# Gather rings of six slots instead of eight, with every sixth V row of the first tile added by VectorE

### What is the reference?

```python
def peer_ffn(hn, w_peer_q, sub_keys1, sub_keys2, expert_u, expert_v):
    q = (t @ w_peer_q).reshape(T, PEER_HEADS, 2, PEER_HALF)
    s1 = jnp.einsum('thd,hkd->thk', q[:, :, 0], sub_keys1)
    s2 = jnp.einsum('thd,hkd->thk', q[:, :, 1], sub_keys2)
    ...                                   # top 16 of 16 x 16 sums for each token and head
    def block(args):
        xt, e, g = args
        act = jax.nn.gelu(jnp.einsum('nkd,nd->nk', expert_u[e], xt), approximate=False)
        return jnp.einsum('nk,nkd->nd', g * act, expert_v[e])
```

### Which lines change?

- Both rings have six slots. U rows lie in block 0 (four slots) and the first half of block 1, V rows in block 4 (four) and the second half of block 1.
- Block 5 is no longer part of a ring. It takes the second half of `w_peer_q` once and keeps it for both tiles, so that this half is loaded once instead of twice (2 MB less). Its load for tile 0 waits until the last projection is made.
- For the 21 rows of tile 0 with r % 6 == 5, VectorE multiplies the V row by its weight and adds it to the residual `h`; ScalarE makes no diagonal matrix and TensorE no product for those rows. Each is put into VectorE's program right behind the next row's dot product. Tile 1 has all its rows on TensorE.
- GpSimd's first gather waits for half of the query products and for the first head's indices; the wait for all scores stands ahead of row 4.
- Ahead of the second block, the two halves of `w_out2` are loaded in the other order, and the wait for all V rows stands ahead of the second of them.

```diff
--- before.py
+++ after.py
@@ -27,7 +27,7 @@
 NSUB = P // SUB
 
 HEADS, NKEYS, TOPK = 8, 128, 16
-RING = 8
+RING = 6
 UNITS = REAL * HEADS
 ALL_ROWS = UNITS * TOPK
 TILE_ROWS = HEADS * TOPK
@@ -67,6 +67,19 @@
 SECOND_PACE = 5
 SECOND_EARLY = 2
 OUT_FROM, PQ_FROM, PQ_PACE = 59, 98, 3
+
+
+VECTOR_SLOT = 5
+
+
+def by_vector(r):
+
+    return r % RING == VECTOR_SLOT and r < TILE_ROWS
+
+
+def rows_before(r, vector):
+
+    return sum(by_vector(x) == vector for x in range(r))
 
 
 def woven(r):
@@ -252,8 +265,8 @@
 
         mixn_of = [at(8, [D]), at(42, [D])]
         sq_of = [at(4, [2, 512]), at(59, [2, 512])]
-        mixT_of = [late(5, 2, [KD, P]), at(63, [KD, P])]
-        hn2T_of = [late(5, 3, [KD, P]), at(12, [KD, P])]
+        mixT_of = [late(1, 2, [KD, P]), at(63, [KD, P])]
+        hn2T_of = [late(1, 3, [KD, P]), at(12, [KD, P])]
         qpT_of = [late(1, 0, [HEADS, P]), at(24.5, [HEADS, P])]
         keyT_of = [late(1, 1, [HEADS, NKEYS]), at(42, [HEADS, NKEYS])]
         hn2_of = [at(54, [D]), at(30, [D])]
@@ -284,8 +297,8 @@
         iota16 = small2[:, 192:208]
         gla_ss = small2[:, 0:8].rearrange("p (t a) -> p t a", t=2)
         gla_rr = small2[:, 8:16].rearrange("p (t a) -> p t a", t=2)
-        uring = [blk((0, 1)[s // 4], [4, D])[:, s % 4, :] for s in range(RING)]
-        vring = [blk((4, 5)[s // 4], [4, D])[:, s % 4, :] for s in range(RING)]
+        uring = [blk(s // 4, [4, D])[:, s % 4, :] for s in range(RING)]
+        vring = [blk((4, 1)[s // 4], [4, D])[:, s % 4 + s // 4 * 2, :] for s in range(RING)]
 
 
         hM2 = at(0, [D])
@@ -416,14 +429,13 @@
             sp_q.dma_start(blk(3, [KD, W_COLS]), block_of(w_out, W_COLS)).then_inc(S("w_out_loaded1"), 16)
             sp_q.wait_ge(S("proj_made"), STEP_END[4])
             sp_q.dma_start(blk(0, [KD, W_COLS]), block_of(w_peer_q, 0)).then_inc(S("w_pq_loaded"), 16)
-            sp_q.dma_start(blk(4, [KD, W_COLS]), block_of(w_peer_q, W_COLS)).then_inc(S("w_pq_loaded"), 16)
             sp_q.wait_ge(S("proj_made"), len(PJ))
+            sp_q.dma_start(blk(5, [KD, W_COLS]), block_of(w_peer_q, W_COLS)).then_inc(S("w_pq_loaded"), 16)
             sp_q.dma_start(keyT_of[0], keys).then_inc(S("keys_loaded"), 16)
 
 
             sp_q.wait_ge(S("mix_made"), 2)
-            for i in range(2):
-                sp_q.dma_start(blk(2 + i, [KD, W_COLS]), block_of(w_peer_q, i * W_COLS)).then_inc(S("w_pq_loaded"), 16)
+            sp_q.dma_start(blk(2, [KD, W_COLS]), block_of(w_peer_q, 0)).then_inc(S("w_pq_loaded"), 16)
             sp_q.dma_start(keyT_of[1], keys).then_inc(S("keys_loaded"), 16)
             sp_q.wait_ge(S("score_ready"), UNITS)
             sp_q.dma_start(hM2[0:META, :], meta2).then_inc(S("h2_loaded"), 16)
@@ -434,8 +446,9 @@
                 .then_inc(S("w_in2_loaded"), 16)
 
             sp_q.wait_ge(S("dot_ready"), ALL_ROWS)
+            sp_q.dma_start(blk(0, [KD, W_COLS]), block_of(w_out2, 0)).then_inc(S("w_out2_loaded"), 16)
+            sp_q.wait_ge(S("row_used"), rows_before(ALL_ROWS, False))
             sp_q.dma_start(blk(1, [KD, W_COLS]), block_of(w_out2, W_COLS)).then_inc(S("w_out2_loaded"), 16)
-            sp_q.dma_start(blk(0, [KD, W_COLS]), block_of(w_out2, 0)).then_inc(S("w_out2_loaded"), 16)
 
             w1v = w_ff1.rearrange("(k p) n -> p k n", p=P)
             w2v = w_ff2.rearrange("(g c p) n -> p g c n", p=P, c=FF_GROUP)
@@ -448,7 +461,6 @@
                 sp_q.dma_start(blk(FF_AT[s] + 1, [FF_GROUP, D]), w2v[:, bass.ds(g, 1), :, :].rearrange("p g c n -> p (g c) n"))\
                     .then_inc(S(f"w_ff2_loaded{s}"), 16)
 
-            sp_q.wait_ge(S("row_used"), ALL_ROWS)
             load_ff1(0, 0)
             sp_q.wait_ge(S("proj2_made"), len(PJ2))
             load_ff1(1, 1)
@@ -524,16 +536,21 @@
                     in_offset=bass.IndirectOffsetOnAxis(ap=uidx[:, u % 3, k:k + 1], axis=0),
                 ).then_inc(S(f"u_row{r % RING}"), 16)
                 if r >= RING:
-                    pool.wait_ge(S("row_used"), r + 1 - RING)
+                    if by_vector(r - RING):
+                        pool.wait_ge(S("row_added"), rows_before(r - RING + 1, True))
+                    else:
+                        pool.wait_ge(S("row_used"), rows_before(r - RING + 1, False))
                 nc.gpsimd.indirect_dma_start(
                     out=vring[r % RING], out_offset=None, in_=expert_v,
                     in_offset=bass.IndirectOffsetOnAxis(ap=uidx[:, u % 3, k:k + 1], axis=0),
                 ).then_inc(S(f"v_row{r % RING}"), 16)
 
-            pool.wait_ge(S("score_ready"), HEADS)
+            pool.wait_ge(S("pq_made"), HEADS // 2)
             for u in range(UNITS):
                 pool.wait_ge(S("uidx_ready"), u + 1)
                 for k in range(TOPK):
+                    if (u, k) == (0, 4):
+                        pool.wait_ge(S("score_ready"), HEADS)
                     gather(u, k)
 
 
@@ -770,11 +787,16 @@
                 r, p = u * TOPK + k, u % 2
                 act.wait_ge(S("dot_ready"), r + 1)
                 link(nc.scalar.activation(ggel[:, p, k:k + 1], dots[:, p, k:k + 1], ACT.Gelu))
-                link(nc.scalar.activation(gw[:, p, k:k + 1], ggel[:, p, k:k + 1], ACT.Copy, scale=gate[:, u % 3, k:k + 1]))
-                if r >= DIAGS:
-
-                    act.wait_ge(S("row_used"), r + 1 - DIAGS)
-                nc.scalar.activation(diag_of[u // HEADS][:, r % DIAGS, :], ident[:, :], ACT.Copy, scale=gw[:, p, k:k + 1])\
+                weight = nc.scalar.activation(gw[:, p, k:k + 1], ggel[:, p, k:k + 1], ACT.Copy, scale=gate[:, u % 3, k:k + 1])
+                if by_vector(r):
+                    weight.then_inc(S("weight_ready"), 1)
+                    return
+                link(weight)
+                n = rows_before(r, False)
+                if n >= DIAGS:
+
+                    act.wait_ge(S("row_used"), n + 1 - DIAGS)
+                nc.scalar.activation(diag_of[u // HEADS][:, n % DIAGS, :], ident[:, :], ACT.Copy, scale=gw[:, p, k:k + 1])\
                     .then_inc(S("diag_ready"), 1)
 
             def second_mixing(r):
@@ -1328,8 +1350,21 @@
                     out=uring[r % RING], in0=uring[r % RING], scalar=1.0, in1=dot_banks(u // HEADS)[:, :],
                     op0=ALU.mult, op1=ALU.mult, accum_out=dots[:, u % 2, k:k + 1]).then_inc(S("dot_ready"), 1)
 
+            def add_row(r):
+
+                u, k = divmod(r, TOPK)
+                n = rows_before(r, True)
+                dve.wait_ge(S(f"v_row{r % RING}"), (r // RING + 1) * 16)
+                dve.wait_ge(S("weight_ready"), n + 1)
+                if n:
+                    dve.wait_ge(S("row_added"), n)
+                nc.vector.scalar_tensor_tensor(
+                    out=h[:, 0, :], in0=vring[r % RING], scalar=gw[:, u % 2, k:k + 1], in1=h[:, 0, :],
+                    op0=ALU.mult, op1=ALU.add).then_inc(S("row_added"), 1)
+
             def add_experts(t):
-                dve.wait_ge(S("row_used"), TILE_ROWS * (t + 1))
+                dve.wait_ge(S("row_used"), rows_before(TILE_ROWS * (t + 1), False))
+                dve.wait_ge(S("row_added"), rows_before(TILE_ROWS * (t + 1), True))
                 nc.vector.tensor_tensor(h[:, t, :], h[:, t, :], pairs[t][:, :], ALU.add).then_inc(S("y_added"), 1)
 
             def final_norm(t):
@@ -1400,6 +1435,8 @@
             for u in range(UNITS):
                 for k in range(TOPK):
                     dot(u, k)
+                    if u * TOPK + k >= 1 and by_vector(u * TOPK + k - 1):
+                        add_row(u * TOPK + k - 1)
                     second_mixing(u * TOPK + k)
                     if u in (0, HEADS - 1):
                         route_step(u + 1 + k // 8, 2 * (k % 8))
@@ -1812,10 +1849,10 @@
             def queries(t, c, ks=range(KD)):
                 if c == 0 and 0 in ks:
                     pe.wait_ge(S("hn2T_ready"), 2 * t + 2)
-                    pe.wait_ge(S("w_pq_loaded"), 32 * t + 32)
+                    pe.wait_ge(S("w_pq_loaded"), 16 * t + 32)
                 if c >= 2:
                     pe.wait_ge(S("qpT_ready"), t * HEADS + c - 1)
-                b = (0, 4)[c // 4] if t == 0 else 2 + c // 4
+                b = 5 if c >= 4 else 2 * t
                 for k in ks:
                     ins = nc.tensor.matmul(ps(c % 2)[:, 0:P], w_slice(b, (c % 4) * P, P)[:, k, :], hn2T_of[t][:, k, :],
                                            start=(k == 0), stop=(k == KD - 1))
@@ -1901,14 +1938,15 @@
                     ins.then_inc(S(made), 1)
 
             for r in range(ALL_ROWS):
-                t = r // TILE_ROWS
-                pe.wait_ge(S("diag_ready"), r + 1)
-                pe.wait_ge(S(f"v_row{r % RING}"), (r // RING + 1) * 16)
-                for half in range(2):
-                    ins = nc.tensor.matmul(pairs[t][:, 512 * half:512 * half + 512], diag_of[t][:, r % DIAGS, :],
-                                           vring[r % RING][:, 512 * half:512 * half + 512],
```

(11 more changed lines are left out.)

### Where does the old version spend its time?

How to read it: one execution, slowest core, us unless ns; L and a number is a source line. 1 busy time by engine, 2 the same in 40 slices (tenths; PEclk the granted TensorE clock), 3 DMA queues, 4 the chain that set the end, 5 groups by cost and what they waited for, 6 DMA issues and landing times.

```text
span 1219.6 us, 12981 instructions
## 1 busy us (share of the span) xinstructions
PE 1044.0 (86%) x4248; PEld 642.1 (53%) x4248; DVE 692.4 (57%) x1558; ACT 542.9 (45%) x1333; POOL 503.1 (41%) x555
## 2 busy tenths in 40 slices
PE   4989998799988967997667788898986887999996
PEld 4777757344433322552223244443536745998995
DVE  6342224687786655477457766665444654744743
ACT  5333333588554433354246434445332722634542
POOL 1000100777777776777457777776750000000000
PEclk9988798799999998999899999999998987999999
DMA  9421400999999999999999999999985310455420
GB/s 354 173 82 39 168 18 1 349 409 410 408 407 409 409 405 406 409 409 401 403 408 410 409 409 409 409 409 409 406 314 207 138 37 34 150 195 207 175 102 34
DMA packets 106430, 345.77 MB, mean 284 GB/s; under 512 B 10128, under 2 KB 10144, under 8 KB 106240
## 3 DMA queue, kind: packets, MB, share of 16 engines
q0 software_dynamic: 73856, 268.73, 55.5%
q1 hardware_dynamic: 32512, 76.27, 17.1%
HBM read 343.92 MB, written 1.05 MB: 283 GB/s over the span
## 4 chain that ended last, share of the span: by engine, by line
PE 46%; DMA 24%; POOL 11%; ACT 6%; DVE 6%; issue 5%; SPq 0%; DVEq 0%; POOLq 0%
DMA wblk<-in_expert_u,small 23%; PE banks L1668 12%; PE banks L1908 10%; PE banks L1653 8%; PE banks L2043 8%; POOL wblk L528 6%; POOL wblk L522 5%; PE banks L2000 2%; PE banks L1820 2%; DVE wblk L1327 2%; PE banks L1897 1%; PE banks L1803 1%; DMA wblk<-in_w_in 1%; ACT area L777 1%; ACT L772 1%
## 5 line engine op out<-in xcount | busy, mean ns | idle before, releaser
L1908 PE MATMUL banks<-wblk,area 128*128 128x512 f32 x1024 | 510.8, 629 | 108.3 <-ACT area L777 96.4
L1327 DVE SCALAR_TENSOR_TENSOR wblk<-wblk,banks 128x1024 f32<-128x1024 f32 x256 | 312.3, 1220 | 237.7 <-DMA wblk<-in_expert_u,small 237.2
L1908 PEld LDWEIGHTS banks<-wblk,area 128*128 128x128 f32 x1024 | 182.0, 194 | 352.1 <-ACT area L777 194.2
L528 POOL DMA_INDIRECT wblk<-in_expert_v,small x256 | 244.3, 954 | 122.4 <-PE banks L1908 67.3
L522 POOL DMA_INDIRECT wblk<-in_expert_u,small x256 | 241.4, 943 | 121.9 <-issue 70.5
L772 ACT ACTIVATE small<-small 128x1 f32<-128x1 f32 x256 | 51.6, 201 | 327.1 <-DVE wblk L1327 326.5
L777 ACT ACTIVATE area<-ident,small 128x128 f32<-128x128 f32 x256 | 102.9, 402 | 10.4 <-PE banks L1908 2.1
L2043 PE MATMUL banks<-area_r 128*128 128x256 f32 x512 | 95.0, 288 | 2.2 <-DVE area_r L1558 2.2
L1668 PE MATMUL banks<-wblk_r,area_r 128*128 128x512 f32 x384 | 87.8, 389 | 0.0
L2043 PEld LDWEIGHTS banks<-area_r 128*128 128x128 f32 x512 | 82.3, 197 | 2.8 <-DVE area_r L1558 2.6
L1668 PEld LDWEIGHTS banks<-wblk_r,area_r 128*128 128x128 f32 x384 | 71.8, 188 | 14.7
(11 more groups left out here) (290 smaller groups left out, 1220.6 us busy)
## 6 DMA issues: line engine op xcount, KB each, us to landing
wblk<-in_w_ff SPq DMA_DIRECT2D x16, 2048.0 KB, 8.3
wblk<-in_w_in SPq DMA_DIRECT2D x8, 2048.0 KB, 12.6
wblk<-in_w_out SPq DMA_DIRECT2D x4, 2048.0 KB, 8.2
wblk<-in_w_peer_q SPq DMA_DIRECT2D x4, 2048.0 KB, 16.4
wblk<-in_expert_u,small POOLq DMA_INDIRECT x256, 15.7
wblk<-in_expert_v,small POOLq DMA_INDIRECT x256, 15.6
area<-in_w_in SPq DMA_DIRECT2D x1, 3072.0 KB, 51.6
row<-in_rows SPq DMA_DIRECT2D x1, 2564.0 KB, 20.4
```

The costliest lines, as they stand in the source:

```text
L528: nc.gpsimd.indirect_dma_start(out=vring[r % RING], out_offset=None, in_=expert_v, in_offset=bass.IndirectOffsetOnAxis(ap=uidx[:, u % 3, k ...
L1327: nc.vector.scalar_tensor_tensor(out=uring[r % RING], in0=uring[r % RING], scalar=1.0, in1=dot_banks(u // HEADS)[:, :], op0=ALU.mult, op1= ...
L1908: ins = nc.tensor.matmul(pairs[t][:, 512 * half:512 * half + 512], diag_of[t][:, r % DIAGS, :], vring[r % RING][:, 512 * half:512 * half + ...
```

### How long did it take before?

| what | value |
|---|---|
| time, median of 3 | 1222.47 us |
| profiled execution | 1221.3 us, span 1219.6 us |
| TensorE busy | 1044.0 us (86%) |
| VectorE busy | 692.4 us (57%) |
| ScalarE busy | 542.9 us (45%) |
| GpSimd busy | 503.1 us (41%) |
| indirect gathers | 268.73 MB |
| direct loads and stores | 76.27 MB |
| a U gather, from issue to landing | 15.7 us (median of 256) |
| mean clock granted to TensorE | 0.943 of full speed |

### What was predicted before the run?

The prediction took DMA bandwidth to bound the gathers: 1222.5 us - 9.6 us (earlier start 4.5, fewer bytes 5.1) + 2.5 us for bubbles = 1215.4 us, 8 times in 10 between 1206 and 1229 us.

### Did it help?

The kernel now needs 0.67% less time.

The changed kernel took 1211.77 us (median of 9 runs, 1209.41 to 1214.60), the kernel before 1220.54 us (median of 9, 1217.37 to 1224.85). The ratio is 0.9933 with a 95% interval of 0.9918 to 0.9948, which is a gain of 6.3 to 10.0 us; at the medians it is 8.8 us. The profiled executions had spans of 1212.9 and 1219.6 us, 6.7 us apart.

The account below looks back on a forecast made before the run.

Parts of the forecast that it names:

- the gathers are bound by DMA: From first to last gather, DMA engines are full at 407 to 408 GB/s; a row's two gathers cost 2.57 us.
- Forecast for that load: Inside the full gather stretch, one 2.1 MB load falls away; at 408 GB/s this gains 5.1 us.
- The earlier start: First gather, held by all heads' scores until 213.9 us, can begin near 209.4 us, worth 4.5 us.
- six slots running dry: In the gathers, a slot comes round in 15.4 us instead of 20.6; 2.5 us allowed for bubbles.
- the engine without slack: In tile 0 TensorE is busy 20.0 of 20 us, and its V rows hold GpSimd for 67.3 us.
- The relief: In tile 0, 21 rows moved to VectorE take 4 x 0.63 us each off TensorE, so it can keep pace.
- VectorE would wait for ScalarE's weight at each sixth row: At the 21 moved rows of tile 0, VectorE is held behind ScalarE each time.
- the path to a slower kernel: VectorE's hold passes to the dots, six slots run dry: 25 us of bubbles, 1238 us; chance of slower 0.20.
- the reordered loads behind the gathers: Behind the gathers, the loads in changed order are off the path; no gain was counted for them.
- The sum: Whole kernel: 9.6 us gained from start and load, 2.5 us lost to bubbles, 1222.5 us to 1215.4 us.

### Why was the prediction right, and where it was not?

The main cause of the gain: the gathers of the 256 steps ("rows", one U row and one V row for each of 128 tokens) are bound by DMA, and the change starts them earlier and takes 2.1 MB out of them. With GpSimd's wait for all scores and the second load of the query weights both put back, and everything else of the change kept, the kernel took 1225.4 us, no faster than the 1220.5 us before; the changed kernel took 1211.8 us.

- That the gathers are bound by DMA was read from 407 to 408 GB/s at their beginning, middle and end. It held: the mean rate from the first to the last dot product is 404 GB/s before and after, and one more load of 2.1 MB, of data that lay there already, brought the time from 1211.8 to 1218.7 us. Forecast for that load were 2.1 MB / 408 GB/s = 5.1 us. In the profiles its place is between the 80th and the 96th dot product: the three kernels that make the load need 52.6 to 54.1 us there, the three that don't 47.2 to 47.9 us. That is 4.7 to 6.9 us; the 6.9 us at the medians are of that size too, and what is over 5.1 us stays open. The Trainium skill, in "DMA: Bandwidth & Descriptors", section "Where 436 GB/s comes from", gives 435.2 GB/s as the ceiling of the 16 ports; the trace agrees, in that it stays under it, with 407 to 409 GB/s where the queue is full.
- The earlier start was put at 4.5 us. The step missed slightly: GpSimd needs 0.93 us from the indices to its first issue, for which the estimate had 0.3 us, so 3.9 us were won between indices and first gather. With GpSimd's wait for all scores alone put back, the last dot product came 4.4 us later, counted from the first indices, in the profile; the median rose by 3.3 us, with intervals that overlap.
- For six slots running dry 2.5 us were allowed, and the cost was of that size or somewhat more: the first 80 dot products take 209.3 us in the changed kernel, 2.9 us more than with eight slots (206.4 us), and 209.9 to 211.6 us in the four variants of it that were run, all with six. Behind the 96th, six slots cost nothing that the profiles show. With start and load both put back, what is left of the change is 2.6 us slower than the kernel before (0.6 to 4.5).
- TensorE was seen as the engine without slack in the first tile, and its relief as what lets it keep the pace. That was read too broadly. TensorE was busy without a gap from 270 to 290 us, but for 42.45 of 50 us from 400 to 450 us, which is still the first tile. Of the 67.3 us that GpSimd waited for TensorE before the change, 45.7 us lie behind 560 us, in the second tile, which keeps all its rows on TensorE:

```profile
POOL wblk L528 <- PE banks L1908: 45.7, 48, 4.0
```

- The relief was also smaller: 21 x 4 x 0.63 = 53 us were to come off TensorE, and the busy time of the V-row products fell from 510.8 to 483.1 us, by 27.7 us. The 0.63 us is the mean length of one product, but products overlap: 510.8 us for 1024 of them is 0.50 us each, and those that were left took a little longer. With all rows on TensorE and six slots the DMA rate fell to 382 or 383 GB/s from 230 to 310 us, and the profile shows 3.3 us more; but the times, 1213.9 against 1211.8 us, have intervals that overlap, and the kernel with only the second load put back, which keeps VectorE's rows, took nearly as long for its first 80 rows (211.4 against 211.6 us). So the relief is worth some 3 us at best, and that it is worth anything is likely but not shown. With eight slots the same busy TensorE had left the rate at 408 GB/s.
- The step that failed is that VectorE would wait for ScalarE's weight at each sixth row, and with it the path to a slower kernel. The waits of VectorE at its 21 additions, and of GpSimd for them, in the changed kernel (sum, times, longest), and the longest one with the ScalarE instruction that makes the weight:

```profile
DVE h L1361 <- issue: 3.1, 2, 2.5
```

```profile
POOL wblk L543 <- DVE h L1361: 2.2, 1, 2.2
```

```profile
300.68 0.30 ACT L790 ACTIVATE small<-small 128x1 f32<-128x1 f32 x1
...
301.07 1.28 DVE L1361 SCALAR_TENSOR_TENSOR h<-wblk,small,h 128x1024 f32<-128x1024 f32 x1 [2.47 <-issue]
```

VectorE was idle ahead of only 2 of the 21 additions, for 3.1 us, and GpSimd waited for one of them, 2.2 us. The wait that was feared does exist: the addition at 301.07 us began when ScalarE had made the weight, at 300.98 us, late because it had worked on the second tile's mixer before. But each addition stands behind the next row's dot product, which takes 1.22 us and itself often waits for its U row; in 19 of 21 cases that was enough for ScalarE.

- That the reordered loads behind the gathers are off the path held: from the last dot product to the end it is 306.6 us after the change and 306.9 us before.
- The sum: a gain of 7.1 us from 1222.5 us was forecast; it was 8.8 us from a median that came out at 1220.5 us over nine runs, so 2.0 of the 3.6 us between forecast and result are the starting point's. In the two profiles the stretch from the first indices to the last dot product is 8.4 us shorter: 4.0 us won up to the first dot product, 2.9 us lost in the first 80 rows, 6.4 us won in the 16 rows of the load, 0.9 us behind them.

### What carries over to other kernels?

In a stretch bound by DMA bandwidth, count bytes and the moment of the first transfer: here 2.1 MB less were worth 5 to 7 us where the load had stood, and a first gather 3.9 us earlier was worth 4 us up to the first dot product. A ring only has to be deep enough that the queue is seldom empty: landing 9 us after the issue gave the same mean rate as 16 us, and the block that the smaller ring left free paid for the 3 us or so that it lost. When a ring gets smaller, look for the engine that lets its slots go late; here that was TensorE, between 230 and 310 us.

### What did the runs show that was not expected?

The part ahead of the gathers differs between executions by more than some effects measured here. Windows of the changed kernel and of the one with all rows on TensorE, in a stretch in which both have the same program, and then the copy of the last projection in each:

```profile
60.00:130.00 70.00, 63.44 (x335) 52.30 (x334) 20.58 (x62) 23.84 (x62) 2.88 (x10) 0.79 0.18 64
```

```profile
60.00:130.00 70.00, 63.38 (x362) 51.65 (x361) 21.04 (x64) 25.25 (x65) 3.34 (x11) 0.85 0.19 67
```

```profile
165.46 0.60 ACT L613 ACTIVATE area<-banks 128x512 f32<-128x512 f32 x1 [1.14 <-PE banks L1690]
```

```profile
161.22 0.60 ACT L613 ACTIVATE area<-banks 128x512 f32<-128x512 f32 x1 [1.34 <-PE banks L1690]
```

The mean clock granted to TensorE was 0.79 in one and 0.85 in the other, so a mixture of its two levels (2.4 and 1.2 GHz), with TensorE busy for 63.4 of the 70 us in both, and the last projection is copied at 165.5 us in the one and at 161.2 us in the other. In the six profiles the copy comes the earlier the higher that clock is: at 161.2 us with 0.85, at 162.4 and 163.3 us with 0.82, at 165.5 to 166.3 us with 0.79. The 4.2 us between the two go straight into the span: by their spans the changed kernel (1212.9 us) would have looked slower than the run with all rows on TensorE (1212.2 us), though its gathers took 3.3 us less. What decides the clock there was not tried.
